# The pool mixer of a hybrid decoder step: project first with tokens on partitions, then average with a constant band matrix

**Trace summary.** How to read it: one execution, slowest core, us unless ns; L and a number is a source line. 1 busy time by engine, 2 the same in 40 slices (tenths; PEclk the granted TensorE clock), 3 DMA queues, 4 the chain that set the end, 5 groups by cost and what they waited for, 6 DMA issues and landing times.

```text
span 2434.2 us, 42600 instructions; the slowest of 8 cores (2430.0 to 2434.8 us)
## 1 busy us (share of the span) xinstructions
PE 2357.5 (97%) x15576; PEld 1488.9 (61%) x15576; DVE 898.7 (37%) x1818; ACT 627.8 (26%) x1468; POOL 290.2 (12%) x512
## 2 busy tenths in 40 slices
PE   7999999999999998999999999989999999989998
PEld 3555655666666665666656665556666666656665
DVE  3222587422242235222432248762224322452224
ACT  4111154311121214212231114432111211151111
POOL 0001143001000100000000013400010001020010
PEclk9999999999999999999999999999999999999999
DMA  7437432444535342444564434354343544324442
GB/s 159 82 65 135 62 45 43 75 75 70 83 62 87 64 76 40 94 70 78 103 150 68 90 60 70 54 71 75 67 68 62 88 71 68 64 49 78 68 72 74
DMA packets 68265, 184.80 MB, mean 76 GB/s; under 512 B 9600, under 2 KB 18112, under 8 KB 67776
## 3 DMA queue, kind: packets, MB, share of 16 engines
q0 software_dynamic: 53424, 157.18, 39.9%
q1 hardware_dynamic: 14640, 24.90, 3.5%
HBM read 329.25 MB, written 11.99 MB: 140 GB/s over the span
## 4 chain that ended last, share of the span: by engine, by line
PE 87%; DVE 7%; issue 3%; ACT 1%; DMA 1%; POOL 0%; DVEq 0%; SPq 0%; ACTq 0%; POOLq 0%
PE ps_gupair L304 69%; PE ps_bk L304 18%; DVE sb_hT L697 2%; DVE sb_rp L764 1%; DVE sb_st L796 1%; DMA sb_wring<-wgu 1%; DMA sb_xs<-xin 0%; DVE sb_xs L705 0%; PE ps_bk L410 0%; DVE sb_xs L670 0%; POOL sb_reg L918 0%; ACT sb_rp L524 0%; DVE sb_rp L760 0%; DVE sb_ovl L746 0%; DVEq L274 0%
## 5 line engine op out<-in xcount | busy, mean ns | idle before, releaser
L304 PE MATMUL ps_gupair<-sb_hT,sb_wring 128*128 128x384 bf16 (+4 forms) x8688 | 1337.3, 317 | 13.7 <-DVE sb_xs L871 5.3
L304 PEld LDWEIGHTS ps_gupair<-sb_hT,sb_wring 128*128 128x128 bf16 x8688 | 851.5, 98 | 494.7 <-issue 27.6
L663 DVE TENSOR_TENSOR sb_ovl<-sb_rp,ps_gupair 128x384 bf16<-128x384 f32 (+4 forms) x528 | 278.7, 528 | 967.9 <-PE ps_gupair L304 962.5
L505 ACT ACTIVATE sb_rp<-ps_gupair 128x384 f32<-128x384 f32 (+4 forms) x528 | 247.6, 470 | 994.8 <-PE ps_gupair L304 994.6
L304 PE MATMUL ps_bk<-sb_ovl,sb_wring 128*128 128x384 bf16 (+4 forms) x2304 | 373.3, 315 | 2.0 <-DVE sb_xs L865 2.0
L304 PE MATMUL ps_gupair<-sb_ovl,sb_wring 128*128 128x384 bf16 (+4 forms) x2304 | 373.3, 315 | 1.1 <-DVE sb_xs L670 0.5
L304 PEld LDWEIGHTS ps_bk<-sb_ovl,sb_wring 128*128 128x128 bf16 x2304 | 225.1, 98 | 127.5 <-issue 3.4
L304 PEld LDWEIGHTS ps_gupair<-sb_ovl,sb_wring 128*128 128x128 bf16 x2304 | 225.2, 98 | 126.3 <-issue 1.7
L899 POOL DMA_DIRECT2D sb_wring<-wgu x176 | 93.2, 531 | 1228.7 <-PE ps_gupair L304 1108.3
L524 ACT ACTIVATE sb_rp<-sb_xs 128x384 f32<-128x384 f32 (+4 forms) x168 | 84.2, 501 | 430.2 <-DVE sb_xs L670 430.2
L697 DVE SCALAR_TENSOR_TENSOR sb_hT<-sb_xs,sb_cst,ps_bk 128x384 bf16<-128x384 f32 (+4 forms) x280 | 146.8, 583 | 25.7 <-ACT ps_bk L534 25.4
(11 more groups left out here) (126 smaller groups left out, 837.4 us busy)
## 6 DMA issues: line engine op xcount, KB each, us to landing
sb_wring<-wgu POOLq DMA_DIRECT2D x176, 512.0 KB, 5.6
sb_wring<-wd POOLq DMA_DIRECT2D x128, 352.0 KB, 5.5
sb_wring<-wmi POOLq DMA_DIRECT2D x46, 256.0 KB, 5.5
sb_wring<-wmo POOLq DMA_DIRECT2D x16, 256.0 KB, 5.0
sb_xs<-xin SPq DMA_DIRECT2D x4, 768.0 KB, 17.8
y_main<-sb_xs SPq DMA_DIRECT2D x8, 384.0 KB, 2.5
sb_xs<-xin SPq DMA_DIRECT2D x4, 400.0 KB, 8.1
sb_xs<-xin SPq DMA_DIRECT2D x1, 1536.0 KB, 9.3
```

The costliest lines, as they stand in the source:

```text
L304: return self.e.matmul(out, lhsT=lhsT, rhs=rhs, start=start, stop=stop)
L505: self.e.activation(out=M.rp[:, sl.i, 0:n], in_=M.bank[ug.i][:, 0:n], func=AF.Silu).then_inc(S.silu.h, S.silu.tick((g.i, f, j, s.idx)))
L663: self.e.tensor_tensor(out=M.aT[:, j, s.c0:s.c1], in0=M.rp[:, sl.i, 0:n], in1=M.bank[uu.i][:, 0:n], op=ALU.mult).then_inc(S.a.h, S.a.tick( ...
```

**Starting point.**

| what | value |
|---|---|
| time, three runs | 2437.09, 2887.13, 2887.62 us |
| the profiled execution: its own time, span of the slowest core | 2436.8 us, 2434.8 us |
| spans of the 8 cores | 2430.0 to 2434.8 us |
| TensorE (PE) busy | 2357.5 us, 97% |
| VectorE (DVE), ScalarE (ACT), GpSimd (POOL) busy | 37%, 26%, 12% |
| the 360 matmuls of the means (both groups) | 59.1 us busy |
| 924.4 to 975.0 us, first pool stage: PE, DVE, ACT busy | 42.4, 25.8, 21.9 us of 50.6 |
| granted TensorE clock there: 924.4 to 938, 938 to 952, 952 to 975 | 1.00, 0.88, 0.93 of full |

**Reference program.**

```python
POOL_WINDOWS = (2, 4, 8, 16)
def pool_mixer(u_ext, pos_ext, n_out, w_group, scale):
    ...
    for gi, win in enumerate(POOL_WINDOWS):
        ...
        cnt = jnp.minimum(win, pos_ext + 1).astype(jnp.float32)
        outs.append(wsum / cnt[None, :, None] - uf[..., gi * POOL_GC:(gi + 1) * POOL_GC])
    p = jnp.stack(outs, axis=2)[:, -n_out:].astype(u_ext.dtype)
    z = jnp.einsum("blgc,gce->blge", p, w_group).reshape(b, n_out, D_MODEL)
    return z * scale
    ...
        x = x + 0.5 * swiglu(rmsnorm(x, g[0]), ...)
        x = x + mix
        x = x + 0.5 * swiglu(rmsnorm(x, g[2]), ...)
```

**Patch.** The weights are laid out so that a projection has tokens on partitions: `pool_project` multiplies a block of 128 tokens of `hT` (as weights of the array) by the 256 x 256 matrices of two feature groups, and ScalarE copies the result to `pq`, which lies in the region of the FFN's `a`. `pool_z` then multiplies `pq` by a constant band matrix `band` (loaded from memory), which holds the running mean less the token and turns the result back to features on partitions; the 15 tokens ahead of a block come from the block before it. The blocks of the next sub-tile are projected between the rows `z` of the present one.

```diff
-    def pool_means(self, g, s, gi, kc, np_, u):
...
-        for i in range(win):
-            r = self.mm(M.bank[u.i][:, 0:np_], M.Dg[:, gi, 0 if i == 0 else 1], M.H(k, s.c0 - i, s.c0 - i + np_), i == 0, i == win - 1)
-        r.then_inc(S.pm.h, S.pm.tick((g.i, s.idx, k)))
...
-            i = self.mm(M.bank[u.i][:, 0:n], w.ap[:, gi * 2 + e_, kc], M.ppT[pp][:, k, 0:n], kc == 0, kc == 1)
-        i.then_inc(S.z.h, S.z.tick((g.i, s.idx, 2 * gi + e_)))
+    def pool_project(self, g, b, hf, t0, si, w, u):
...
+        for i_ in range(2):
+            gi = 2 * hf + i_
+            for kc in range(2):
+                self.wait_ge(S.h, (g.i, 4, si, 2 * gi + kc))
+                i = self.mm(M.bank[u.i][:, 256 * i_:256 * i_ + 256], M.hT[:, 2 * gi + kc, 16 + t0:144 + t0], w.ap[:, 2 * gi + kc], kc == 0, kc == 1)
+        i.then_inc(S.pm.h, S.pm.tick((g.i, b, hf)))
+    def pool_z(self, g, s, m, blocks, w, u):
...
+        for b in (blocks[0] - 1,) + blocks:
+            self.wait_ge(S.pp, (g.i, b, m // 4))
+        last = len(blocks) - 1
+        for i_, b in enumerate(blocks):
+            e = 128 * i_ + 128
+            self.mm(bank[:, e - 128:e], M.pq[:, b, o], M.band[:, gi, 0:128], i_ == 0, False)
+        if n < s.n:
+            for kc in range(2):
+                self.wait_ge(S.pl, ("spp", 2 * gi + kc))
+                self.mm(bank[:, n:s.n], w.ap[:, 2 * gi + kc, m % 2], M.spp[:, 2 * gi + kc], False, False)
+        for i_ in range(last + 1):
+            b = blocks[i_] - 1
+            c = 144 if b == 0 else 128
+            i = self.mm(bank[:, 128 * i_:128 * i_ + 15], M.pq[:, b, o], M.band[:, gi, c:c + 15], False, i_ == last)
+        i.then_inc(S.z.h, S.z.tick((g.i, s.idx, m)))
...
+    def pool_project(self, g, b, hf, t0, si, w, u):
+        M, S = self.M, self.S
+        self.wait_ge(S.y, (g.i, 2, KC - 1, 2))
+        self.wait_ge(S.pm, (g.i, b, hf))
+        self.e.copy(out=M.pq[:, b, 512 * hf:512 * hf + 512], in_=M.bank[u.i]).then_inc(S.pp.h, S.pp.tick((g.i, b, hf)))
...
+        if f == 3:
+            self.wait_ge(S.z, (g.i, 2, KC - 1))
...
+PACE = ((2, 1, 2), (4, 1, 2))
+BLOCKS = (((1, 2), (3, 4, 5), (6, 7, 8)), ((1, 2, 3), (4, 5, 6), (7, 8)))
...
+        def project(b):
+            si = 0 if b == 0 else next(i for i in range(3) if b in BLOCKS[g.i][i])
+            t0 = g.out - 16 if b == 0 else g.out + 128 * (b - 1)
+            for hf in range(2):
+                u = self.bank(1 + self.count("pb") % 3)
+                U.pool_project(g, b, hf, t0, si, w, u)
+                u.rel = S.pp, (g.i, b, hf)
+                yield
...
+        ahead = Feed()
+        ahead.put(*(project(b) for b in (0,) + BLOCKS[g.i][0]))
+        ahead.pop(4)
+        nm.flush()
+        nm.stat(nm.subs[2])
+        ahead.pop()
         for si in range(3):
...
+            if si < 2:
+                ahead.put(*(project(b) for b in BLOCKS[g.i][si + 1]))
+            for m in range(KC):
+                z(si, m)
                 nxt.flush()
                 squares()
-                if gi == 2 and si > 0:
-                    nxt.stat(nxt.subs[si - 1])
-                if gi == 3 and si > 0:
-                    q.put(nxt.hs(nxt.subs[si - 1]))
...
+                if si > 0 and m == 1:
+                    nxt.stat(nxt.subs[si - 1])
+                if si > 0 and m == 2:
+                    q.put(nxt.hs(nxt.subs[si - 1]))
+                ahead.pop(1)
+                q.pop(PACE[g.i][si])
+            ahead.pop()
+            if si == 0:
+                q.pop()
+        q.pop()
...
+    bandd[:, gi, 0:143] = ((d >= 0) & (d < win)) / win - (d == 0)
+    bandd[0:16, gi, 144:159] = bandd[112:128, gi, 128:143]
```

More of the change, by code:

```diff
@@ L120, in tensor_reduce, with tensor_tensor_reduce @@
         return self
+    def tensor_tensor_reduce(self, *a, **k):
+        return self
     def reciprocal(self, *a, **k):
@@ L173, in __init__ @@
         self.maskd = din("maskd", [128, 3, 512])
+        self.bandd = din("bandd", [128, 4, 160])
         self.ckd = din("ck", [16, 128, 128])
@@ L203, in __init__ @@
         self.spp = view(ovl, NJ * TG * 2 - 1024, (KC, 64), BF16)
+        self.pq = view(ovl, NJ * TG * 2 - 1024 - 9 * 2048, (9, 1024), BF16)
         r2 = sb("reg2", (27392 // 2,), BF16)
@@ L214, in __init__ @@
         self.pT = view(r2, 5120, (2, 256), BF16)
-        self.ppT = [view(r2, 6400 * i, (KC, SW), BF16) for i in range(2)]
         self.pa = [view(r2, 12800 + 1216 * i, (304,), F32) for i in range(4)]
@@ L237, in __init__ @@
         self.nsm = sb("nsm", (2,), F32)
-        self.Dg = sb("Dg", (4, 2, 128), BF16)
+        self.band = sb("band", (4, 160), BF16)
         self.bank, self.pair = [], []
@@ L297 @@
     sample_q = s_scores = s_soft = s_tr = s_cpy = s_pv = s_out = nothing
-    pool_means = pool_z = pool_add = pool_carry = pool_hist = pool_hist_store = sample_hist = nothing
+    pool_project = pool_z = pool_add = pool_carry = pool_hist = pool_hist_store = sample_hist = nothing
     sample_row = sample_hist_store = finish = nothing
@@ L489, in pool_z @@
-    def pool_z(self, g, s, gi, e_, w, pp, u, sampled):
-        M, S, n = self.M, self.S, s.n
         self.wait_rel(u)
         self.wait_w(w)
-        for kc in range(2):
-            k = 2 * gi + kc
-            self.wait_ge(S.pp, (g.i, s.idx, k))
-            i = self.mm(M.bank[u.i][:, 0:n], w.ap[:, gi * 2 + e_, kc], M.ppT[pp][:, k, 0:n], kc == 0, kc == 1)
-        i.then_inc(S.z.h, S.z.tick((g.i, s.idx, 2 * gi + e_)))
+        if g.i == 1 and b == 0:
+            self.wait_ge(S.hcar, "in")
@@ new lines, in pool_project @@
+        for i_ in range(2):
[6 more added lines that the diff above has]
+        M, S = self.M, self.S
+        gi, n, o = m // 2, min(s.c1, g.pend) - s.c0, slice(128 * m, 128 * m + 128)
+        bank = M.bank[u.i]
+        self.wait_rel(u)
+        self.wait_ge(S.bnd, "in")
+        for b in (blocks[0] - 1,) + blocks:
[13 more added lines that the diff above has]
+        i.then_inc(S.z.h, S.z.tick((g.i, s.idx, m)))
@@ L615, in s_cpy @@
         self.e.copy(out=M.pT[:, sl, 0:128], in_=M.bankb[u.i][:, 0:128]).then_inc(S.spta.h, S.spta.tick(n))
-    def pool_means(self, g, s, gi, kc, np_, u, pp):
+    def pool_project(self, g, b, hf, t0, si, w, u):
         M, S = self.M, self.S
[L619 to L626, removed]
+        self.wait_ge(S.y, (g.i, 2, KC - 1, 2))
+        self.wait_ge(S.pm, (g.i, b, hf))
+        self.e.copy(out=M.pq[:, b, 512 * hf:512 * hf + 512], in_=M.bank[u.i]).then_inc(S.pp.h, S.pp.tick((g.i, b, hf)))
     def pool_carry(self, g):
@@ L630, in pool_carry @@
         self.wait_ge(S.h, (g.i, 4, 2, KC - 1))
-        self.e.copy(out=M.hT[:, :, 1:16], in_=M.hT[:, :, 16 + e - 15:16 + e]).then_inc(S.hcar.h, S.hcar.tick("in"))
+        self.e.copy(out=M.hT[:, :, 0:16], in_=M.hT[:, :, e:16 + e]).then_inc(S.hcar.h, S.hcar.tick("in"))
 class VectorE(Engine):
@@ L643, in constants @@
         self.e.tensor_copy(out=M.identb[:, :], in_=M.cs(C_ID, 128)).then_inc(S.cset.h, S.cset.tick("ident"))
[L644 to L649, removed]
         for kvh in range(2):
@@ L693, in h @@
         if nm.ni == 5:
-            last = min(s.idx + 1, 2)
-            for k_ in range(KC):
-                self.wait_ge(S.pm, (g.i, last, k_))
+            for hf in range(2):
+                self.wait_ge(S.pm, (g.i, BLOCKS[g.i][s.idx][-1], hf))
         self.e.scalar_tensor_tensor(out=M.H(k, s.c0, s.c1), in0=M.X(s, k), scalar=M.cs(C_GAIN + nm.ni * 8 + k), in1=M.bank[u.i][:, 0:s.n],
@@ L904, in later @@
         self.e.dma_start(out=M.maskb[:, :, :], in_=M.maskd[:, :, :]).then_inc(S.msk.h, S.msk.tick("in", 16))
+        self.e.dma_start(out=M.band[:, :, :], in_=M.bandd[:, :, :]).then_inc(S.bnd.h, S.bnd.tick("in", 16))
     def sample_kv(self, g):
@@ L1686, in squares, with z @@
                 nxt.sq(*rows.popleft())
[L1688 to L1691, removed]
+        def project(b):
+            si = 0 if b == 0 else next(i for i in range(3) if b in BLOCKS[g.i][i])
+            t0 = g.out - 16 if b == 0 else g.out + 128 * (b - 1)
+            for hf in range(2):
                 u = self.bank(1 + self.count("pb") % 3)
[L1693 to L1703, removed]
+                U.pool_project(g, b, hf, t0, si, w, u)
+                u.rel = S.pp, (g.i, b, hf)
+                yield
+        def z(si, m):
+            s, u = subs[si], self.y_bank()
+            U.pool_z(g, s, m, BLOCKS[g.i][si], w, u)
+            U.pool_add(g, s, m, u)
+            u.rel = S.x, (g.i, 5, si, m)
+            rows.append((m, s))
         def outs(s):
@@ L1718, in samples @@
             yield
-        prev = None
-        for si in range(3):
[L1722 to L1726, removed]
+        ahead = Feed()
[4 more added lines that the diff above has]
+        ahead.pop()
+        for si in range(3):
+            if si < 2:
+                ahead.put(*(project(b) for b in BLOCKS[g.i][si + 1]))
+            for m in range(KC):
+                z(si, m)
                 nxt.flush()
                 squares()
```

(18 more changed lines are left out.)

**Outcome.** The kernel now needs 0.76% less time.

The changed kernel takes 2416.39 us against 2436.66 us before (medians of 20 runs each); the ratio is 0.9924 with a 95% interval of 0.9909 to 0.9938. The forecast was 2406 us, within 2393 to 2422.

What follows compares the result with a forecast made beforehand. The prediction took TensorE, busy for 97% of the span, to bound the kernel. Removing about 17 and 14 us from the two pool stages, 31 in all, from 2436.8 us gave 2406 us, range 2393 to 2422.

Steps and rivals of the forecast that it cites:

- 31 us off the stages: Both pool stages: total time the change would remove, 31 us, all of it on the path.
- TensorE's new work: Each pool stage: projection matmuls, short matmuls and sums of squares would take TensorE 20 to 26 us.
- The price of the short matmuls: Pool stage: 0.06 us to 104 ns for each short matmul, so 8 to 13 us for 128.
- The 42.4 us: Stretch of the first pool stage before the change: TensorE's work there, set against the new 20 to 26 us.
- ScalarE's work: Pool stage: 18 wider copies replace 24, at most 11.5 us either way; with its squares about 22 us.
- 30 us for the first stage (25.8 plus waits): First pool stage: VectorE's unchanged 25.8 us plus waits at the start and between sub-tiles make 30 us.
- 32 for the second: Second pool stage: 32 us, as GpSimd's sample sums must be ready for the last sub-tile.
- 17 and 14 us from the stages: First and second pool stage: about 17 and 14 us removed.
- the slow side, weight loads that are not overlapped: Pool stages: short matmuls don't overlap weight loads, about 72 us a stage, kernel 2487 us; chance of slower 0.03.
- GpSimd's sample sums: Second pool stage: these sums must be ready for the last sub-tile, within the 32 us taken for the stage.

**Why the forecast of 2406 us held in its direction and range, and what it mis-sized.**

The main cause of the gain of 20.3 us (2436.66 to 2416.39) is that the pool stages need far fewer matmul columns (in the first stage 76 x 256 + 152 x 384 = 77,824 before, 72 x 256 + 64 x 128 + 64 x 15 = 27,584 after): TensorE's busy time in the first stage fell from 40.25 to 23.05 us and in the second from 39.35 to 25.22 us, and the stages became 9.7 and 5.5 us shorter; another 5.4 us came off right behind them. That TensorE's work was cut well below what the stage then lasts was shown by issuing every projection matmul twice: 6.3 and 6.9 us more of TensorE's busy time made the stages 1.8 and 2.5 us longer, and the kernel 5 us slower. The forecast took 31 us off the stages; 15.2 came.

**TensorE's new work: right.** The forecast had 20 to 26 us a stage. It was 23.05 and 25.22, of which a part is the lower clock: in the run with both cuts that are told of below the first stage kept the full clock, and the same matmuls were 19.80 us. The price of the short matmuls, 0.06 to 0.10 us each, was set too high: at full clock six follow each other in 0.25 us, weight loads included. The 42.4 us that the forecast set beside it are, too, of the stretch of 50.6 us; the old stage itself had 40.25.

**ScalarE's work: right.** Forecast 22 us, measured 22.79. A copy of 512 columns takes 583 ns, 10.0 us for the 18 of the first stage, under the 11.5 us allowed.

**The failed step: "30 us for the first stage (25.8 plus waits)" and 32 for the second.** They measured 37.1 and 40.5. The 25.8 us was VectorE's busy time in a stretch of 50.6 us (924.4 to 975.0), taken as unchanged; in the stage itself (924.61 to 971.40) it was 22.0. The change also moved work into the stage that had stood behind it, above all scaled rows of the next norm, and made it 27.3, near the number assumed. In the second stage VectorE went from 25.9 to 31.1 us. Mis-sized were the waits beside this work: taken as some 4 us "at the start and between sub-tiles", they were 9.8 us in the first stage and 9.4 in the second. In the first stage 2.6 of the 9.8 stood ahead of the first row of `z`, the rest among the rows. The busiest engine's sum is not the stage when the engines take turns. Two limits did this:

- TensorE takes its matmuls in order (in its timeline none starts while the one before it waits), and after each row of `z` it stops for the sum of the squares of the row before, which needs VectorE's add and ScalarE's square first: 11.7 us of waits in 18 places. With the sums issued one row later these waits fell to 2.7 us, the stages to 32.85 and 36.90 us, the kernel to 2407.3 to 2409.4 us.
- Where two scaled rows of the next norm are woven behind each add, VectorE is full and a row takes 1.57 us; it stayed 1.57 with the sums one row later and with TensorE kept at its full clock. With these scaled rows cut to 16 columns (the rest of them left out) the stages were 33.50 and 36.00 us.

That they are two limits and not one chain was shown by both cuts at once: 26.31 and 31.94 us, 2395 to 2396 us. Off the first stage this is 10.8 us, where the single cuts gave 4.3 and 3.6. Only with both limits gone did the stages come under the 30 and 32 us of the forecast.

**The gain ran out also in TensorE's clock, which the forecast left out.** After rows with 0.71 us of waiting in 1.57, the granted clock was 0.66 in the last 11.7 us of the first stage and 0.50 (1.2 GHz) in the 5.4 us behind it, where 24 matmuls took 5.33 us. With extra matmuls in the waits the clock stayed at 1.00, the same 24 took 3.02 us, and the kernel 2412.0 to 2413.4 us: keeping it up was worth 3 to 4 us, of which 2.3 fell on those 24 matmuls. Behind the second stage the first 24 took 4.98 instead of 6.08 us on the slowest core, but 4.66 to 6.19 over all cores, so no price is shown there. The Trainium skill, in "TensorE: Matmul & The Clock Gate", section "Part 1: The HAM clock gate (the "warmup" mystery)", says that the array's clock is halved by default and that activity releases it. This trace agrees: 0.50 behind the waiting rows, 1.00 with them filled. The clock explains little of the missed stage time: with it at 1.00, and those extra matmuls in the rows, the first stage was still 36.47 us.

**Gained where nothing was forecast.** Before, FFN 3 stopped 3.07 and 2.27 us in its first matmuls, since the last adds of the pool stage sat behind eight scaled rows in VectorE's order (4.3 us). From the timelines of the kernel before, TensorE in both groups and VectorE in the first:

```profile
976.44 1.86 PE L304 MATMUL ps_gupair<-sb_hT,sb_wring 128*128 128x256 bf16 x8 [3.07 <-DVE sb_xs L871]
2181.80 1.46 PE L304 MATMUL ps_gupair<-sb_hT,sb_wring 128*128 128x384 bf16 x8 [2.27 <-DVE sb_xs L871]
970.85 4.28 DVE L697 SCALAR_TENSOR_TENSOR sb_hT<-sb_xs,sb_cst,ps_bk 128x384 bf16<-128x384 f32 x8
```

Now these rows are spread over the rows of `z`, and FFN 3 starts without a stop. FFN 3 up to its `down` is 4.2 us shorter in the first group, the part behind the second stage 1.2 us.

**The sum.** Forecast: 17 and 14 us from the stages. Measured: 9.7 and 5.5 from the stages, 5.4 behind them, 20.5 us in the spans. That the time fell inside 2393 to 2422 owes something to luck: without the 5.4 us that nobody forecast it would have been about 2421.8, at the edge of the range. The way to the slow side, weight loads that are not overlapped, did not come: the short matmuls followed each other at 42 ns. (Its 72 us for 200 matmuls at 0.27 + 0.1 us should read 74.) The second stage was not held by GpSimd's sample sums either: the last of them ended at 2147.9 us, the first matmul that reads one started at 2146.1, and no wait of TensorE for them shows.

**Weaving the projection.** With the next sub-tile's projection put ahead of the rows, the kernel took 2423.6 us: of the gain of 20.3 us, some 7 depend on the place of the projections.

What stays open: how much of the stage the add itself would set with full scaled rows spread over more rows of `z`; and what the smaller number of matmul columns would have given alone, with the scaled rows dealt out as before. Neither was run.

**What to carry to other kernels.**

When a change takes a stage's busiest engine off the top, the new length is not the next engine's busy time: write down one turn of the loop (here multiply, add, square, sum) with each engine's order, and see who waits for the newest result of whom. A reduction that nobody needs soon can be issued a row later, and side work on a second engine can be dealt out so that no single row carries more of it than the loop's other engines can cover (a more even deal was not run here). Two such limits can hide each other, so a cut that gives half of what was hoped for may need its partner before it is judged.

**What the runs showed of the hardware that was not expected.**

Short matmuls are cheaper than their own records suggest. In the kernel with TensorE kept busy, six in a row of 128 and 15 columns, each with weights of its own, started at 954.41 us and the matmul behind them at 954.65; in the changed kernel, at full clock in the second stage, six started at 2126.12 and the next matmul at 2126.37, that is 40 and 42 ns each, although a weight load there is recorded at 98 ns and a matmul of 15 columns at 169 ns or more. The Trainium skill, in "TensorE: Matmul & The Clock Gate", section "Architectural detail: the array is 16× 32×32, not 1× 128×128", says that TensorE pulls weight loads ahead of matmuls that are under way; this trace agrees as far as it shows: six loads with records of some 98 ns each and six matmuls fit into 0.25 us.

A lower clock can be a debt that a later stage pays: TensorE waited in the pool stage, and 2.3 us of the price (5.33 against 3.02 us) fell on matmuls of FFN 3 that waited for nothing.
